# Modulation blocks, spectra and normed rows of a filter stage in another order

**Profiler page.** The page is one execution under the profiler, slowest core; times in us unless marked ns, Lnnn a source line. Parts: engine busy times, 40 slices in busy tenths (PEclk is TensorE's granted clock), DMA queues, the critical chain, the costliest instruction groups (busy, mean ns, idle before and its releaser), DMA issues. The chain is left out here.

```text
span 4123.2 us, 55496 instructions
## 1 busy us (share of the span) xinstructions
PE 3780.1 (92%) x23454; PEld 3031.4 (74%) x23454; DVE 1624.5 (39%) x2890; ACT 1135.8 (28%) x2894; POOL 178.3 (4%) x110
## 2 busy tenths in 40 slices
PE   8899998997949999999889999989879499999996
PEld 3466975666429999999735679656664399999995
DVE  4238723878351111111152487248783511111112
ACT  3442212874111111111145322138721111111112
POOL 0000001000000000000000000110000000000000
PEclk9999999998979999999999999999999699999998
DMA  7411021003246787777582110210122477787784
GB/s 278 149 52 47 29 81 71 1 2 128 96 169 232 279 278 269 269 267 277 175 302 85 48 44 31 86 61 1 67 70 101 157 265 271 280 280 273 272 280 173
DMA packets 319422, 648.97 MB, mean 157 GB/s; under 512 B 19838, under 2 KB 57342, under 8 KB 318408
## 3 DMA queue, kind: packets, MB, share of 16 engines
q1 hardware_dynamic: 305640, 596.14, 39.9%
q0 software_dynamic: 9216, 33.56, 3.5%
q10 hardware_dynamic: 4320, 15.73, 1.0%
HBM read 581.41 MB, written 63.98 MB: 157 GB/s over the span
## 5 line engine op out<-in xcount | busy, mean ns | idle before, releaser
L2149 PE MATMUL ps<-arena 128*128 128x144 f32 x8192 | 1015.4, 287 | 10.3 <-DVE arena L2309 10.3
L2149 PEld LDWEIGHTS ps<-arena 128*128 128x128 f32 x8192 | 1008.5, 190 | 17.9 <-DVE arena L2309 17.9
L291 PE MATMUL ps<-arena 128*128 128x384 f32 x1920 | 629.6, 489 | 2.7 <-PEq L89 2.7
L291 PEld LDWEIGHTS ps<-arena 128*128 128x128 f32 x1920 | 364.7, 191 | 251.1 <-issue 7.2
L2173 PE MATMUL ps<-arena 128*128 128x144 f32 x4096 | 507.1, 286 | 0.0
L2173 PEld LDWEIGHTS ps<-arena 128*128 128x128 f32 x4096 | 503.6, 190 | 0.0
L2320 DVE TENSOR_TENSOR arena<-arena,ps 128x144 f32<-128x144 f32 x256 | 77.9, 304 | 920.6 <-ACT arena L2225 920.6
L2225 ACT ACTIVATE arena<-ps 128x144 f32<-128x144 f32 x256 | 74.5, 291 | 1012.0 <-PE ps L2149 1012.0
L433 ACT ACTIVATE arena<-ps 128x384 f32<-128x384 f32 (+1 forms) x192 | 86.2, 449 | 693.2 <-PE ps L291 462.9
L2309 DVE TENSOR_SCALAR arena<-ps,mod 128x128 f32<-128x128 f32 x256 | 87.1, 403 | 435.5 <-PE ps L2129 435.5
L288 PE MATMUL ps<-arena 128*128 128x256 f32 x1152 | 256.4, 380 | 0.0
(11 more groups left out here) (325 smaller groups left out, 3491.8 us busy)
## 6 DMA issues: line engine op xcount, KB each, us to landing
arena<-in_w_gate SPq DMA_DIRECT2D x64, 2048.0 KB, 8.0
arena<-in_w_up SPq DMA_DIRECT2D x64, 2048.0 KB, 14.2
arena<-in_w_down SPq DMA_DIRECT2D x64, 2048.0 KB, 12.4
arena<-in_w_mod SPq DMA_DIRECT2D x24, 2048.0 KB, 15.3
arena<-in_w_in SPq DMA_DIRECT2D x28, 1024.0 KB, 5.1
arena<-in_dft_units SPq DMA_DIRECT2D x26, 512.0 KB, 10.3
arena<-x_rows SPq DMA_DIRECT2D x23, 512.0 KB, 6.1
x_rows<-arena ACTq DMA_DIRECT2D x18, 512.0 KB, 2.6
```

The lines of the kernel that those rows point to most:

```text
L291: last = nc.tensor.matmul(m.ps[:, at:at + TC], m.Wr[:, slot % 2, k, jj * P:(jj + 1) * P], m.hT[:, k, q * TC:(q + 1) * TC], start=(k == 0), ...
L2149: last = nc.tensor.matmul(m.ps[:, at:at + CAP], m.wbuf[:, 2 * h + which, k, q * P:(q + 1) * P], m.xe[:, e % 2, k, :], start=(k == 0), stop ...
```

**Timings so far.**

| what | value |
|---|---|
| median of 3 runs | 4122.88 us (4119.47 to 4123.29) |
| the profiled execution | 4124.99 us, span 4123.2 us, mean granted clock 0.957 |
| TensorE matmul busy over the span | 3780.1 us (92%) |
| VectorE / ScalarE busy | 1624.5 us (39%) / 1135.8 us (28%) |
| fetches of the modulation weights | 24 of 2048.0 KB, median 15.3 us from issue to landing |
| first layer: first matmul of the stage, first of the next stage | 9.19 us, 140.52 us |
| second layer: first matmul of the stage, first of the next stage | 2051.99 us, 2184.49 us |

**Task.**

```python
m = jax.nn.silu(cond.astype(F32)) @ w_mod.astype(F32) + b_mod.astype(F32)
sh1, sc1, g1, sh2, sc2, g2 = jnp.split(m[:, None, :], N_MOD, axis=-1)
h = _rmsnorm(x, p['norm_g'][0]) * (1.0 + sc1) + sh1
...
hid = jnp.sin(freq[0].astype(F32) * (z @ w1.astype(F32) + b1.astype(F32)))
hid = jnp.sin(freq[1].astype(F32) * (hid @ w2.astype(F32) + b2.astype(F32)))
h = (hid @ w3.astype(F32)).reshape(L, 2, HY_ORDER, HY_W)
h = h * jnp.exp(-t[:, :, None, None] * jnp.abs(deltas))
h = h / jnp.sum(jnp.abs(h), axis=(0, 1), keepdims=True)
circ_filter = jnp.concatenate([fwd, jnp.zeros_like(fwd[:1]), bwd[:0:-1]], axis=0)
return jnp.fft.rfft(circ_filter, axis=0)
```

**Modification.** The table of pairs and what follows each of them is written anew: one half of the frequencies after the other, the gate's rows behind the first half, the sums at the end. Modulation blocks 0 to 3 are multiplied before the first pair (0 to 2 before). The other blocks are spread over the pairs, and so are the rows of x, with the context tile, the last of the nine, in a buffer of its own and fourth in the order. All weights of the modulation are asked for before any store of spectra. The fold writes into the places of its inputs, one step after the other. The stores of the folded spectra go in sixteen pieces where there were four, and the projection's first weights are asked for one after each of the last two tiles.

```diff
-PAIRS = [("late", 1, 0), ("early", 1, 0), ("late", 1, 1), ("early", 1, 1),
-         ("late", 0, 0), ("early", 0, 0), ("late", 0, 1), ("early", 0, 1), ("rows", 0, 0), ("ctx", 0, 0)]
-TAKERS = {"late": ("act",), "early": ("act", "dve"), "ctx": ("act",), "rows": ("dve",)}
+PAIRS = [("late", 1, 0), ("early", 1, 0), ("late", 0, 0), ("early", 0, 0), ("gate", 0, 0),
+         ("late", 1, 1), ("early", 1, 1), ("late", 0, 1), ("early", 0, 1), ("ctx", 0, 0), ("sum", 0, 0)]
+TAKERS = {"late": ("act",), "early": ("act", "dve"), "ctx": ("act",), "gate": ("dve",), "sum": ("dve",)}
 TAP_PAIRS = ((4,), (0, 5), (1, 6), (2, 7), (3, 8))
 MAG_ORDER = [0, 8, 4, 5, 6, 7, 1, 2, 3]
-AFTER = {0: [("abs", 4), ("abs", 5)], 1: [("mod", 3), ("edge", 0), ("abs", 6)], 2: [("abs", 7), ("abs", 1)],
-         3: [("mod", 4), ("abs", 2), ("abs", 3)], 4: [("norm", 0), ("mod", 5)], 5: [("norm", 1), ("x", 0)],
-         6: [("norm", 2), ("x", 1)], 7: [("norm", 3), ("x", 2), ("fold", 0)],
-         8: [("mod", 6), ("norm", 4), ("x", 3), ("fold", 1)],
-         9: [("mod", 7), ("norm", 5), ("x", 4), ("mod", 8), ("norm", 6), ("x", 5), ("norm", 7), ("x", 6), ("mod", 9), ("norm", 8),
-             ("x", 7), ("x", 8), ("mod", 10), ("mod", 11), ("turn", 11)]}
+X_ORDER = [0, 1, 2, 8, 3, 4, 5, 6, 7]
+AFTER = {0: [("abs", 4), ("abs", 5), ("abs", 6)],
+         1: [("edge", 0), ("mod", 4), ("abs", 7), ("abs", 1), ("abs", 2), ("abs", 3)],
+         2: [("mod", 5), ("norm", 0)],
+         3: [("norm", 1)],
+         4: [("mod", 6), ("x", 0), ("fold", 0), ("norm", 2)],
+         5: [("x", 1), ("mod", 7), ("norm", 8)],
+         6: [("x", 2), ("norm", 3), ("x", 8), ("mod", 8)],
+         7: [("x", 3), ("norm", 4), ("mod", 9), ("norm", 5)],
+         8: [("x", 4), ("fold", 1), ("mod", 10), ("norm", 6)],
+         9: [("x", 5), ("norm", 7), ("x", 6)],
+         10: [("x", 7), ("mod", 11), ("turn", 11)]}
...
+    GATE = PAIRS.index(("gate", 0, 0))
+    LAST_OF = [PAIRS.index(("early", 0, ft)) for ft in range(2)]
+
+    def banks(q):
+        n = q - (q > GATE)
+        return 2048 if q == GATE else (n % 2) * 1024
+    def slot(t):
+        return 3 if t == LT else (t + 1) % 3
+
+    def x_loads(t):
+        return 1 if t == LT else t // 3 + 1
...
+            for b in range(2):
+                sp.dma_start(m.wmod[:, b], w[b]).then_inc(s[f"w_loaded{b}"], 16)
             sp.dma_start(m.decay[:, :, :], m.d["decay_all"]).then_inc(s["decay_loaded"], 16)
-            sp.dma_start(m.wmod[:, 1], w[1]).then_inc(s["w_loaded1"], 16)
             sp.dma_start(m.layer_small[:, :], m.d["layer_small"][l]).then_inc(s["mod_small"], 16)
+            sp.dma_start(m.wmod[:, 2], w[2]).then_inc(s["w_loaded2"], 16)
 
             def load_w(b):
                 sp.wait_ge(s["w_used"], b - NBUF + 1)
                 sp.dma_start(m.wmod[:, b % NBUF], w[b]).then_inc(s[f"w_loaded{b % NBUF}"], 16)
 
+            load_w(3)
             for p in (2, 1, 3, 0, 8):
                 sp.dma_start(m.funits[p], m.d["dft_units"][p]).then_inc(s[f"unit{p}"], 16)
-            sp.dma_start(m.wmod[:, 2], w[2]).then_inc(s["w_loaded2"], 16)
-            load_w(3)
             load_w(4)
+            sp.dma_start(m.gate_bias[:, :], m.d["gate_bias"][l]).then_inc(s["gate_bias"], 16)
+            sp.dma_start(m.ctx_table[:, :, :], m.d["dft_ctx"][:, 0:2]).then_inc(s["table"], 16)
+            load_w(5)
             sp.wait_ge(s["taps_done"], 2 * len(TAP_PAIRS))
             for t in range(3):
-                sp.dma_start(m.xbuf3[:, t], m.x_in(l)[t * P:(t + 1) * P, :]).then_inc(s[f"x_loaded{t}"], 16)
-            sp.wait_ge(s["w3_folded"], 2)
-            sp.dma_start(m.gate_bias[:, :], m.d["gate_bias"][l]).then_inc(s["gate_bias"], 16)
-            sp.dma_start(m.ctx_table[:, :, :], m.d["dft_ctx"][:, 0:2]).then_inc(s["table"], 16)
-            for b in range(5, 10):
+                sp.dma_start(m.xbuf3[:, slot(t)], m.x_in(l)[t * P:(t + 1) * P, :])\
+                    .then_inc(s[f"x_loaded{slot(t)}"], 16)
+            load_w(6)
+            load_w(7)
+            sp.wait_ge(s["added"], LT - 1)
+            sp.dma_start(m.xbuf8, m.x_in(l)[LAT:TOK, :]).then_inc(s["x_loaded3"], 16)
+            for b in range(8, HB):
                 load_w(b)
-            f = m.spectra_dram[:, 0:8192].rearrange("p (r g f c) -> p r f g c", r=2, g=4, f=2)
+            f = m.spectra_dram[:, 0:8192].rearrange("p (r g f c) -> p r g f c", r=2, g=4, f=2)
+            for i in range(2):
+                sp.wait_ge(s["gate_rows"], 2)
+                sp.dma_start(m.gate_dram[:, i * PC:(i + 1) * PC], m.gate_bias[32 * i:32 * i + 2, :])\
+                    .then_inc(s["stored"], 16)
             for ft in range(2):
+                sp.wait_ge(s["folded"], ft + 1)
                 for part in range(2):
-                    sp.wait_ge(s["folded"], 2 * ft + part + 1)
-                    sp.dma_start(f[:, part, ft], m.folded[ft][part]).then_inc(s["stored"], 16)
-                load_w(10 + ft)
+                    for g in range(4):
+                        sp.dma_start(f[:, part, g, ft], m.folded[ft][part][g]).then_inc(s["stored"], 16)
             wait_taken(sp, PAIRS.index(("ctx", 0, 0)))
             sp.dma_start(m.spectra_dram[:, 8192:], m.f_ctx.rearrange("p n c -> p (n c)")).then_inc(s["stored"], 16)
-            sp.wait_ge(s["gate_rows"], 2)
-            for i in range(2):
-                sp.dma_start(m.gate_dram[:, i * PC:(i + 1) * PC], m.gate_rows[32 * i:32 * i + 2, :])\
-                    .then_inc(s["stored"], 16)
-            sp.wait_ge(s["transposed"], 2 * NT)
             for b in range(2):
+                sp.wait_ge(s["transposed"], 2 * (NT - 1 + b))
                 sp.dma_start(m.Wr[:, b], w_in_block(m, l, b)).then_inc(s["next_w"], 16)
-            sp.wait_ge(s["stored"], 16 * 7)
+            sp.wait_ge(s["stored"], 16 * 19)
...
+            modulate(0)
             pe.wait_ge(s["sine"], 1)
             hidden(1)
-            modulate(0)
+            modulate(1)
             pe.wait_ge(s["sine"], 2)
             pe.wait_ge(s["w3_folded"], 2)
             for p in range(len(TAP_PAIRS)):
                 taps(p)
-                if p in (1, 3):
+                if p in (2, 4):
                     modulate(1 + p // 2)
             for q, (kind, part, ft) in enumerate(PAIRS):
+                base = banks(q)
                 if q < 2:
                     pe.wait_ge(s["taps"], 2 * len(TAP_PAIRS))
-                else:
-                    wait_taken(pe, q - 2)
-                base = (q % 2) * 1024
-                if part == 0 and kind != "rows":
+                elif q != GATE:
+                    wait_taken(pe, max(i for i in range(q) if i != GATE and banks(i) == base))
...
+                keep(layer)
             absolute(0)
             keep(2)
             absolute(8)
+            keep(3)
...
+                if p in (0, 3):
+                    modulation(p // 3)
+            modulation(2)
...
-                dve.wait_ge(s["spectrum"], LAST_LAT + 1)
-                wait_taken(dve, LAST_LAT)
-                if ft:
-                    dve.wait_ge(s["folded"], 2)
+                wait_taken(dve, LAST_OF[ft])
                 (er, gr, fr, kr), (ei, gi, fi, ki) = ([m.parts[part][ft][n // 2][:, n % 2] for n in range(4)] for part in range(2))
-                out = m.folded[ft]
-                nc.vector.tensor_tensor(out[0][:, 0], er, gr, ALU.add)
-                nc.vector.tensor_tensor(out[0][:, 1], er, gr, ALU.subtract)
-                nc.vector.tensor_tensor(out[0][:, 2], fr, ki, ALU.subtract)
-                nc.vector.tensor_tensor(out[0][:, 3], fr, ki, ALU.add).then_inc(s["folded"], 1)
-                nc.vector.tensor_tensor(out[1][:, 0], ei, gi, ALU.add)
-                nc.vector.tensor_tensor(out[1][:, 1], ei, gi, ALU.subtract)
-                nc.vector.tensor_tensor(out[1][:, 2], fi, kr, ALU.add)
-                nc.vector.tensor_tensor(out[1][:, 3], fi, kr, ALU.subtract).then_inc(s["folded"], 1)
-
-            def take_rows(q):
+                dve.wait_ge(s["added"], LT - 1)
+                free = m.spare[ft]
+                for x, y in ((er, gr), (ei, gi), (fr, ki), (fi, kr)):
+                    steps.then_wait(dve, nc.vector.tensor_tensor(free, x, y, ALU.subtract))
+                    steps.then_wait(dve, nc.vector.tensor_tensor(x, x, y, ALU.add))
+                    free = y
+                dve.sem_inc(s["folded"], 1)
...
-        m.gate_bias, m.gate_rows = view(13312, 512), view(13824, 512)
+        m.gate_bias, m.xbuf8 = view(51456, 512), view(36096, D)
         m.fu = view(16640, 2, NT, 512)
         m.parts = [[[view(at, 2, 512) for at in both] for both in part] for part in
-                   (((21248, 23296), (15360, 22272)), ((25856, 26880), (27904, 28928)))]
-        m.folded = [[view(16640, 4, 512), view(18688, 4, 512)], [view(25856, 4, 512), view(23296, 4, 512)]]
+                   (((15360, 13312), (21248, 23296)), ((25856, 26880), (27904, 28928)))]
```

(124 more changed lines are left out.)

1 line of the change is left out of this document (removed).

**Outcome.** About level: a run takes 0.18% less time than it did.

The changed kernel takes 4115.67 us (median of 17 runs, 4114.06 to 4118.1), the kernel before 4123.29 us (17 runs, 4118.46 to 4127.45). The ratio is 0.9982, interval 0.9975 to 0.9989: 7.6 us less. Forecast were 30 us less, 4093 us, in a range from 4077 to 4109 us. The direction was right, the size was four times too large, and the time lies outside the range.

A forecast was written before the change was run, and what follows sets the result against it. The prediction took TensorE's idle time and low-clock stretching in the tail as the bound. First layer: 39, 42.5, 19.5, 9.5 and 3.5 give 114 us, some 10 more 124; about 30 us saved in both stages: 4093 us, range 4077 to 4109.

The forecast's parts named there:

- start of the spectra: First layer: spectra put at 39 us instead of 41.5 us, as two modulation blocks fill waits ahead of the taps.
- end of TensorE's work: First layer: spectra's start, pairs, blocks, tiles and an estimate for gate, sums and context, summed in TensorE's order to 114 us.
- TensorE's idle time in the tail and its stretching at the low clock: Behind the spectra, from 105 to 120 us TensorE works 7.9 of 15 us at clock 0.66; the change removes this.
- the weights of its five blocks come late: Tail behind the spectra: five modulation blocks get their weights late, with transfers at 404 GB/s from 105 to 120 us.
- eight pairs at 5.3 us, eight blocks, nine tiles and the small outputs: First layer: pairs 42.5 us, blocks 19.5, tiles 9.5, and gate, sums and context 3.5 by estimate.
- The last tiles: End of the stage: they wait for the second fold and the next stage's weights, some 10 us together, to 124 us.
- Blocks 0 and 1: Modulation blocks ahead of the taps: they fill waits there, so the spectra start at 39 us although block 3 precedes them.
- the transform matrices behind four weight blocks: Queue ahead of the spectra: matrices stand behind four weight blocks, so the spectra could start 8 us late.
- the way to the other side: Late spectra and late next weights would make the time 4131 us; chance of slower by over 0.2% was 0.02.
- The other part: Tail's queue: sixteen store issues with the serial fold could push the next stage's weights back by 12 us more.

**Why the direction was right and the size was not.**

Moving modulation blocks, row tiles and the first fold in among the spectra's pairs made the kernel faster by 7.6 us (4123.29 to 4115.67 us, ratio 0.9982, 0.9975 to 0.9989) where 30 us were forecast (4093 us). The main cause of the small gain is VectorE's order: it holds TensorE in new places. The change brought the spectra that read the edge rows from the fifth place to the third, but left the two edge operations (two short operations of VectorE that make those rows) behind magnitudes for which VectorE idles up to 6.7 us. TensorE waited 3.7 us per layer for them and ran the next matmuls at a lower clock. With these two operations placed behind the first pair, and nothing else changed, the kernel took 4102.19 us, 13.5 us less. The second cause is the second fold (eight VectorE steps that combine the second half of the spectra), which stands in VectorE's order ahead of the last row tiles: with its arithmetic left out the kernel took 4108.1 us, 7.6 us less. That is the price of the fold in the tail; that another place for it would be cheaper was not shown, as the one later place that was tried cost time. With both it took 4093.76 us. That this is near the forecast of 4093 us is chance, as that kernel leaves out arithmetic that the result needs, and two of its five runs took 4101.5 and 4103.1 us.

What the change did gain came from elsewhere. From the first spectrum to the next stage TensorE idles 16.3 us before and 16.2 us after in the first layer, 15.9 and 15.6 us in the second. Ahead of the spectra its idle time fell from 9.8 to 6.4 us and from 9.2 to 6.3 us, where one more modulation block is now multiplied: 6.3 of the 7.8 us by which the two stages got shorter. This was read from the two traces, and no run separates it.

The forecast was a sum for the first layer, in TensorE's order. Here it is against the trace of the changed kernel:

| term | forecast | measured |
|---|---|---|
| start of the spectra | 39 us | 41.8 us, 2.8 later |
| waits among the pairs | none | 3.73 + 1.90 + 1.96 = 7.6 us |
| waits of the tail before TensorE's last matmul | in the 10 us below | 5.55 + 0.73 = 6.3 us |
| matmuls stretched by the clock (some 7 us by the rows), less what the other terms were too large | none | 5.6 us, by difference |
| end of TensorE's work | 114 us | 114 + 2.8 + 7.6 + 6.3 + 5.6 = 136.3 us |
| from there to the next stage | with the tail's waits some 10 us | 2.4 us |
| next stage | 124 us | 138.7 us |

Point by point:

- That TensorE's idle time in the tail and its stretching at the low clock would go was right of the tail by half, and of the stage not at all. In the tail, from the context pair to the next stage, the idle time fell from 16.3 to 8.7 us; 7.6 us of idling arose among the pairs, where there had been none. The mean granted clock from the first spectrum to the next stage is 0.91 before and 0.91 after, and in the tail alone 0.79 and 0.75.
- That the tail was long because the weights of its five blocks come late was a misreading. The transfers did run at 356 GB/s there, and at 236 GB/s after. But TensorE waited for no weight block in the tail before; 13.3 of its 16.3 us of idling were waits for VectorE, ahead of transposes, the first as in the forecast (3.40 us) and then these:

```profile
110.70 1.09 PE L1093 MATMUL ps<-ident,arena 128*128 128x128 f32 x4 [3.50 <-DVE mod L1314]
...
119.84 1.88 PE L1147 MATMUL ps<-ident,arena 128*128 128x128 f32 x8 [2.89 <-DVE arena L1384]
...
129.31 1.14 PE L1147 MATMUL ps<-ident,arena 128*128 128x128 f32 x8 [3.47 <-DVE arena L1384]
```

  The wait of 3.50 us ends when VectorE is done with the second fold, whose eight steps start from 105.6 to 109.8 us, so a fold ahead of the row work held TensorE before the change too.
- That eight pairs at 5.3 us, eight blocks, nine tiles and the small outputs simply add up to 114 us, with no wait between them, is the step that failed, and it held most of the error: the trace shows 7.6 us of waits among the pairs, all for VectorE, with some 3 us of stretched matmuls behind them, and moving the two edge operations, which removes the largest (3.73 us), made the kernel 13.5 us faster over both layers. The forecast took the durations of the matmuls for the length of the stretch, since before TensorE did not idle there. That it did not was a property of the old order: the edge rows were ready at 56.1 us and needed at 67.1 us. In the new order they were ready at 58.2 us and needed at 54.6 us.
- The last tiles were to wait for the second fold and for the next weights, together some 10 us. As a length of waiting this was about right: the wait for the fold was there (5.55 us, in the second layer too), and with the end it came to 8.7 us. The clock behind the wait was not counted: the sums took 3.41 us where they had taken 1.95.
- Blocks 0 and 1 were to fill waits ahead of the taps, so that the spectra start 2.5 us sooner, at 39 us. Missed by 2.8 us: they start at 41.8 us, with one block more done than before. Block 0 now stands ahead of the small network's second layer and waits 3.1 us for its weights, at 15.28 us; the second layer starts at 18.85 us where it started at 16.14, and the taps behind it start at 25.64 us where they started at 23.04. This eats about half of what the filled waits give. It too was read from the two traces.
- That the transform matrices behind four weight blocks hold the spectra for 8 us was one part of the way to the other side. It did not happen: TensorE waited for no matrix in either layer.
- The other part was that sixteen store issues and the serial fold push the next weights back. In the changed kernel they hardly do; these weights were asked for from 127.3 us on, 3.2 us sooner than before, and with the second half's stores taken out of the tail it took 4113.03 us (0.9965 to 0.9985). But the slack is thin. With the second fold behind the seventh row tile the kernel took 4133.68 us, 18 us more, because the next weights stood in the queue behind its stores; asked for ahead of them, 4121.33 us.

The Trainium skill, page "TensorE: Matmul & The Clock Gate", section "Architectural detail: the array is 16× 32×32, not 1× 128×128", says that VectorE and ScalarE take their instructions strictly first in, first out. The trace agrees for VectorE: the edge operations, whose inputs were ready at about 42 us, started at 56.3 us, behind magnitudes that waited 6.74 and 2.53 us.

**What to carry to other kernels.**

When work of one engine is reordered, follow each operand of the new order back to the engine that makes it and compare the time at which it is ready in the old trace with the time at which it will be needed; an operation that had 11 us of slack can be the bound after the move. An in-order engine's idle time in front of a waiting operation is the place for whatever else is ready: two operations moved there were worth 13.5 us. Work at the end of a stage that feeds stores can be neither ahead of the row chain nor behind it for free; the next thing to try is a place among the earlier work, which no run here did, and it pays to look at what stands behind its stores in the queue. And an idle time that a change is to remove is worth adding up over the whole stage: here it only changed its place.

**What the runs showed of the hardware.**

- A wait of TensorE can cost more than its length, and the length alone does not tell whether it will. After 3.73 us of idling the third pair's first matmuls took 3.58 us instead of 1.98; in the second layer they took 3.75 us, and the eight behind them 4.91 us instead of 3.60. After 5.55 us the granted clock was 0.50 (1.2 GHz) from 125 to 130 us, and the transposes took 1.94 us instead of 1.04. Shorter waits went both ways. After 1.96 us the next modulation block took 3.25 us in the first layer and 1.93 us in the second. After 1.8 us the sums ran at full speed (1.84 us) with the fold's arithmetic left out, and took 2.87 us with the edge operations moved as well. The Trainium skill's page "TensorE: Matmul & The Clock Gate", section "What's actually happening", names the same two levels, 1.2 and 2.4 GHz.
- Eight VectorE steps of the fold on 128 x 512 numbers, each waiting for the one before, start 0.73 us apart; in the kernel before, without such waits, 0.60 us. So eight take 1 us more.
- With the edge operations moved and the fold left out, five runs of one kernel fell into two groups, 4092.5 to 4093.8 and 4101.5 to 4103.1 us. This was not expected and stays open.
